# Neighbourhood attention in blocks of 4 rows by 16 columns, with its bias tables built inside the projection

**Profile.** How to read it: one execution, slowest core, us unless ns; L and a number is a source line. 1 busy time by engine, 2 the same in 40 slices (tenths; PEclk the granted TensorE clock), 3 DMA queues, 4 the chain that set the end, 5 groups by cost and what they waited for, 6 DMA issues and landing times. The chain is left out here.

```text
span 3303.7 us, 56520 instructions
## 1 busy us (share of the span) xinstructions
PE 3051.9 (92%) x19637; PEld 2649.4 (80%) x19637; DVE 1634.1 (49%) x3010; ACT 1361.7 (41%) x1942; POOL 923.4 (28%) x1022
## 2 busy tenths in 40 slices
PE   6999999699789999994999679999999999999798
PEld 5888887588768888884778579989999989999587
DVE  5111111466577777773443655555555555556244
ACT  4000000477567777773222334433444434445232
POOL 1311110355367777772211310000100001100000
PEclk9999999799999999997999879999999999999899
DMA  4222211533254444433333446666765666766332
GB/s 150 83 74 74 74 61 49 160 119 94 65 178 142 142 155 129 136 123 117 129 118 112 153 144 201 207 209 203 215 221 190 215 204 204 220 211 229 109 133 84
DMA packets 296436, 481.74 MB, mean 146 GB/s; under 512 B 40702, under 2 KB 227070, under 8 KB 286078
## 3 DMA queue, kind: packets, MB, share of 16 engines
q1 hardware_dynamic: 277886, 442.43, 39.7%
q0 software_dynamic: 9216, 33.56, 4.4%
q10 hardware_dynamic: 9216, 4.20, 0.4%
HBM read 386.10 MB, written 94.04 MB: 145 GB/s over the span
## 5 line engine op out<-in xcount | busy, mean ns | idle before, releaser
L2138 DVE TENSOR_TENSOR ex_w_lo<-gate_w_st,ex_w_hi 128x2048 fp32r<-128x2048 f32 x192 | 440.1, 2293 | 350.0 <-ACT ex_w_hi L2074 350.0
L2239 PE MATMUL ex_gu_ps<-ex_xt_hi,ex_w_hi 128*128 128x256 f32 x2048 | 574.2, 280 | 15.6 <-PE ex_y_ps L2260 11.0
L2241 PE MATMUL ex_gu_ps<-ex_xt_hi,ex_w_lo 128*128 128x256 f32 x2048 | 574.1, 280 | 0.0
L2240 PE MATMUL ex_gu_ps<-ex_xt_lo,ex_w_hi 128*128 128x256 f32 x2048 | 573.9, 280 | 0.0
L2074 ACT ACTIVATE ex_w_hi<-gate_w_st 128x2048 fp32r<-128x2048 f32 x192 | 367.5, 1915 | 319.2 <-PE ex_y_ps L2260 173.7
L2239 PEld LDWEIGHTS ex_gu_ps<-ex_xt_hi,ex_w_hi 128*128 128x128 f32 x2048 | 386.3, 189 | 22.5 <-issue 22.5
L2241 PEld LDWEIGHTS ex_gu_ps<-ex_xt_hi,ex_w_lo 128*128 128x128 f32 x2048 | 386.2, 189 | 0.0
L2240 PEld LDWEIGHTS ex_gu_ps<-ex_xt_lo,ex_w_hi 128*128 128x128 f32 x2048 | 386.1, 189 | 0.0
L362 PE MATMUL pr_out<-pr_h_hi,pr_w_all 128*128 128x512 f32 x1024 | 321.5, 393 | 14.4 <-DVE pr_h_lo L291 8.5
L1116 DVE CUSTOM_DVE_ANT_0 df_probs<-df_s_ps,df_bias,df_nmax 128x512 f32<-128x512 f32 x384 | 272.1, 747 | 114.8 <-PE df_s_ps L1171 91.4
L2059 POOL DMA_INDIRECT h_res<-ex_y,ex_tokens_out x32 | 51.0, 1595 | 983.2 <-DVE ex_y L2171 935.5
(11 more groups left out here) (258 smaller groups left out, 5865.5 us busy)
## 6 DMA issues: line engine op xcount, KB each, us to landing
df_bias<-alibi SPq DMA_DIRECT2D x64, 1024.0 KB, 5.0
gate_w_st<-in_w_gate SPq DMA_DIRECT2D x64, 1024.0 KB, 5.2
gate_w_st<-in_w_up SPq DMA_DIRECT2D x64, 1024.0 KB, 5.4
gate_w_st<-in_w_down SPq DMA_DIRECT2D x64, 1024.0 KB, 5.0
feat_t<-pr_stage SPq DMA_DIRECT2D x64, 256.0 KB, 2.4
pr_wst<-in_w_in SPq DMA_DIRECT2D x12, 1024.0 KB, 6.3
pr_xt<-in_x SPq DMA_DIRECT2D x16, 512.0 KB, 4.1
v_tok<-pr_stage SPq DMA_DIRECT2D x32, 256.0 KB, 2.0
```

What stands on the lines that cost most here:

```text
L2138: dve.tensor_tensor(w_lo[r][:, :], w_st[r][:, :], w_hi[r][:, :].bitcast(F32), ALU.subtract).then_inc(wlo_ready, 1)
L2239: pe.matmul(dst, hi[:, k, cols], xt_hi[:, k, :], start=(k == 0), stop=False)
L2240: pe.matmul(dst, hi[:, k, cols], xt_lo[:, k, :], start=False, stop=False)
L2241: mm = pe.matmul(dst, lo[:, k, cols], xt_hi[:, k, :], start=False, stop=(k == KB - 1))
```

**Old kernel.**

| what | before |
|---|---|
| time, median of three | 3300.84 us |
| the profiled execution, its own time | 3305.64 us |
| its span | 3303.7 us |
| TensorE busy | 3051.9 us (92%) |
| VectorE busy | 1634.1 us (49%) |
| ScalarE busy | 1361.7 us (41%) |
| GpSimd busy | 923.4 us (28%) |
| neighbourhood, 700 to 760 us: TensorE, VectorE, ScalarE, GpSimd busy of 60 us | 57.79, 39.21, 43.64, 28.02 us |
| GpSimd's product of 128x128, and of 128x512 (next stage), mean | 456 ns, 1346 ns |
| ScalarE's exponential of 128x512 and its read of the sum, mean | 713 ns, 190 ns |
| VectorE's bias and maximum of 128x512, mean | 691 ns |

**Reference program.**

```python
def neighbourhood_attention(q, k, v, rpb):
    rows = S // GRID_W                      # 32 rows of 64 columns
    kh = min(NA_KH_MAX, rows)               # 8 rows of keys
    ...
    kblk = np.clip(np.arange(ncb) * NA_COL_BLOCK - NA_KW // 2, 0, GRID_W - NA_KEY_COLS)
    kcol = kblk[:, None] + np.arange(NA_KEY_COLS)
    cstart = np.clip(qcol - NA_KW // 2, 0, GRID_W - NA_KW)
    kc = kcol[:, None, :]
    col_ok = (kc >= cstart[..., None]) & (kc < cstart[..., None] + NA_KW)
    dc = np.clip(kc - qcol[..., None] + NA_KW - 1, 0, 2 * NA_KW - 2)
    ...
    def row(r):
        rs = jnp.clip(r - kh // 2, 0, rows - kh)
        ...
        s = jnp.einsum('bnqhd,brnjhd->bhnqrj', q_r, k_b).astype(jnp.float32)
        s = jnp.where(mask, s + bias[None], -jnp.inf)
        pr = jax.nn.softmax(s, axis=(-2, -1))
        o = jnp.einsum('bhnqrj,brnjhd->bnqhd', pr.astype(v.dtype), v_b)
```

**Patch.** Queries are taken in units of 4 rows by 16 columns for two heads (again 128 partitions and 128 steps). The keys of a unit are 11 rows by 32 columns (352), or 8 rows by 32 (256) for the first and last group of rows, one quarter of the units. The probabilities are transposed in three blocks (two at the edges), and the values take as many products. The queries of a pair are no longer prepared step by step: GpSimd makes the high and low parts of a whole pair, in 32 instructions on 64 partitions (16 of 128 elements and 16 of 384), and a table with the row mask (1056 elements). This stands before the first step for pair 0 and in the middle of the loop of one pair for the next. All steps are unrolled. The biases, padded with the mask value, are mirrored and turned inside `project`, and the stage `bias_tables` is gone. The attention output is stored by units, and `mix_out` gathers it with two more transfers for each tile.

```diff
-NA_KEYS = KH * GRID_W
+RB = 4
+CB = 16
+NCB = GRID_W // CB
+KCOLS = 2 * KW
+MID_ROWS = RB - 1 + KH
+TAB_ROWS = RB + KH
+KEY_COL = [min(max(CB * n - KW // 2, 0), GRID_W - KCOLS) for n in range(NCB)]
+TAB_OF = [0] + [1] * (NCB - 2) + [2]
...
+            pool.memset(pad[:, :, :], NEG).then_inc(pad_filled, 1)
+            pool.memset(mirror[:, :, :], 0.0).then_inc(mirror_ready, 1)
+            pool.wait_ge(mirror_ready, 1)
+            pool.affine_select(out=mirror[:, :, :], in_=mirror[:, :, :], compare_op=ALU.not_equal, fill=1.0, base=1 - CB,
+                               pattern=[[-CB, NA_HEADS], [1, CB]], channel_multiplier=1).then_inc(mirror_ready, 1)
...
+            def table_rows():
+                act.wait_ge(pad_filled, 1)
+                rows = na_rpb.rearrange("l h r c -> (l h r) c")
+                for v, (lo, hi) in enumerate(((NEAR, FAR), (NEAR, NC), (0, FAR))):
+                    act.dma_start(pad[:, v, SIDE + lo:SIDE + hi], rows[:, lo:hi]).then_inc(pad_in, 16)
+                act.wait_ge(pad_in, 16 * 3)
+                act.dma_start(rpb_rows, pad[:, :, :].rearrange("p v c -> p (v c)")).then_inc(pad_out, 16)
+                act.wait_ge(pad_out, 16)
+                act.wait_ge(squares, TILES)
+                for h in range(NA_HEADS):
+                    for v, first, wide, at in ((0, 0, ALL, 0), (1, CB, CB, ALL), (2, CB, CB, ALL + CB)):
+                        seen = bass.AP(rpb_rows.tensor, h * NR * 3 * WIDTH + v * WIDTH + first,
+                                       [[1, CB], [3 * WIDTH, NR], [1, wide]])
+                        act.dma_start(tab[h * CB:(h + 1) * CB, :, at:at + wide], seen).then_inc(mirrored, 16)
+            def table_out():
+                act.wait_ge(tab_ready, 3)
+                whole = na_tab.rearrange("h i s r c -> (h i) s r c")
+                for seg, col, first, wide in ((0, 0, ALL, CB), (0, CB, KCOLS, CB), (1, 0, CB // 2, KCOLS),
+                                              (2, 0, 0, CB), (2, CB, ALL + CB, CB)):
+                    act.dma_start(whole[:, seg, :, col:col + wide], tab[:, :, first:first + wide]).then_inc(tab_out, 16)
...
             for c in range(1, CHUNKS):
                 chunk_high(c)
+                if c == TAB_AT - 1:
+                    table_rows()
+                if c == TAB_AT + 2:
+                    table_out()
+            act.wait_ge(tab_out, 16 * 5)
...
+            with dve.Fori(2, first) as v:
+                for s in range(4):
+                    result(v, s)
+            for part in range(3):
+                dve.wait_ge(tab_turned, part + 1)
+                dve.tensor_copy(tab[:, part * NR // 3:(part + 1) * NR // 3, :].rearrange("p r c -> p (r c)"),
+                                turned[:, part, 0:NR // 3 * SPAN]).then_inc(tab_ready, 1)
+            with dve.Fori(first, 24) as v:
                 for s in range(4):
                     result(v, s)
...
             for c in range(1, CHUNKS):
+                if c == TAB_AT + 1:
+                    pe.wait_ge(mirrored, 16 * 3 * NA_HEADS)
+                    pe.wait_ge(mirror_ready, 2)
+                    pe.wait_ge(lo_ready, 2 * TILES)
+                    for part in range(3):
+                        pe.matmul(turned[:, part, 0:NR // 3 * SPAN], mirror[:, :, :].rearrange("p h i -> p (h i)"),
+                                  tab[:, part * NR // 3:(part + 1) * NR // 3, :].rearrange("p r c -> p (r c)"),
+                                  start=True, stop=True).then_inc(tab_turned, 1)
...
-    UNROLL = 4
+    GROUPS = ROWS // RB
+    UNITS = GROUPS * NCB
+    HALF = UNITS // 2
+    STEPS = PAIRS * UNITS
     LAG = 4
+    EARLY_ROWS = 2 * RB
+    CHUNKS = ((0, EARLY_ROWS), (EARLY_ROWS, ROWS))
+    SPLIT_AT = UNITS // 2
     with Parts(nc, "na") as m:
...
-        k_hi = [m.sb(f"k_hi{i}", [P, SEQ], F32R) for i in range(2)]
-        k_lo = [m.sb(f"k_lo{i}", [P, SEQ], F32R) for i in range(2)]
-
-        v_sb = [[m.sb(f"v_sb{i}{o}", [P, TILES - o, P]) for o in range(2)] for i in range(2)]
-        table = [m.sb(f"table{i}", [P, 2 * KH - 1, GRID_W]) for i in range(2)]
-        q_own = [m.sb(f"q_own{b}", [P, P]) for b in range(2)]
-        q_hi = [m.sb(f"q_hi{b}", [P, P], F32R) for b in range(2)]
-        q_lo = [m.sb(f"q_lo{b}", [P, P], F32R) for b in range(2)]
-        probs = [m.sb(f"probs{b}", [P, NA_KEYS]) for b in range(UNROLL)]
+        q_hi = [m.sb(f"q_hi{i}", [P, NCB, GROUPS, 2, RB * CB], F32R) for i in range(2)]
+        q_lo = [m.sb(f"q_lo{i}", [P, NCB, GROUPS, 2, RB * CB], F32R) for i in range(2)]
+        k_hi = [m.sb(f"k_hi{i}", [P, ROWS, GRID_W], F32R) for i in range(2)]
+        k_lo = [m.sb(f"k_lo{i}", [P, ROWS, GRID_W], F32R) for i in range(2)]
+        v_sb = [m.sb(f"v_sb{i}", [P, GROUPS, NCB, P]) for i in range(2)]
+        table = [m.sb(f"table{i}", [P, 3, TAB_ROWS, KCOLS]) for i in range(2)]
+        inside = [m.sb(f"inside{i}", [P, 3, MID_ROWS, KCOLS]) for i in range(2)]
+        outside = m.sb("outside", [P, MID_ROWS])
+        probs = [m.sb(f"probs{b}", [P, MID_ROWS * KCOLS]) for b in range(4)]
         nmax = [m.sb(f"nmax{b}", [P, 1]) for b in range(2)]
         sums = [m.sb(f"sums{b}", [P, 1]) for b in range(2)]
...

...
             def load(h):
+                if h >= 2:
+                    sp.wait_ge(biased, (h - 1) * UNITS)
+                    sp.wait_ge(pv_done, (h - 1) * UNITS)
                 if h >= 1:
+                    sp.wait_ge(k_lo_ready, 2 * h)
+                    sp.wait_ge(q_lo_ready, 4 * NCB * h)
+                for c in range(2):
+                    sp.dma_start(chunk(k_st, c), chunk(k_dram[h], c)).then_inc(k_loaded[c], 16)
+                    sp.dma_start(chunk(q_st, c), chunk(q_dram[h], c)).then_inc(q_loaded[c], 16)
...
             for h in range(PAIRS):
@@ -535,57 +601,55 @@
                 sp.wait_ge(alibi_ready, PARTS * (h + 1))
                 sp.dma_start(alibi[h], dist[:, :]).then_inc(alibi_stored, 16)
...
+            def queries(h, c):
+                rows = slice(*CHUNKS[c])
+                groups = slice(rows.start // RB, rows.stop // RB)
+                def piece(t, hh, n):
+                    return t[h % 2][hh * DH:(hh + 1) * DH, n, groups, hh, :].rearrange("p g (r i) -> p g r i", i=CB)
+                def raw(hh, n):
+                    whole = q_st[hh * DH:(hh + 1) * DH, :].rearrange("p (g r n i) -> p n g r i", r=RB, n=NCB, i=CB)
+                    return whole[:, n, groups, :, :]
+                done = 2 * NCB * (2 * h + c)
+                pool.wait_ge(q_loaded[c], 16 * (h + 1))
+                for hh in range(2):
+                    pool.wait_ge(q_hi_ready, done + NCB * hh)
+                    for n in range(NCB):
+                        pool.tensor_copy(piece(q_hi, hh, n), raw(hh, n)).then_inc(q_hi_ready, 1)
+                for j, hh in enumerate((1, 0)):
+                    pool.wait_ge(q_hi_ready, done + 2 * NCB)
+                    pool.wait_ge(q_lo_ready, done + NCB * j)
+                    for n in range(NCB):
+                        pool.tensor_tensor(piece(q_lo, hh, n), raw(hh, n), piece(q_hi, hh, n).bitcast(F32),
+                                           ALU.subtract).then_inc(q_lo_ready, 1)
+            def inside_rows(h):
+                pool.wait_ge(table_loaded[h % 2], 16 * 2 * RB * (h // 2 + 1))
+                pool.wait_ge(masked, 5)
                 pool.sem_inc(ticks, 1)
...
+            for i in range(2):
+                pool.memset(q_lo[i][0:DH, :, :, 1, :].bitcast(F32), 0.0).then_inc(zeroed[i], 1)
+                if i == 0:
+                    identity_steps(pool, ident, consts)
+                    pool.memset(outside[:, :], 0.0).then_inc(masked, 1)
+                    for hh in range(2):
+                        part = outside[hh * DH:(hh + 1) * DH, :]
+                        pool.wait_ge(masked, 2 * hh + 1)
+                        pool.affine_select(out=part, in_=part, compare_op=ALU.is_ge, fill=NEG, base=CB - 1,
+                                           pattern=[[CB, MID_ROWS]], channel_multiplier=-1).then_inc(masked, 1)
+                        pool.wait_ge(masked, 2 * hh + 2)
+                        pool.affine_select(out=part, in_=part, compare_op=ALU.is_ge, fill=NEG, base=CB * (KH - 1),
+                                           pattern=[[-CB, MID_ROWS]], channel_multiplier=1).then_inc(masked, 1)
+                    pool.wait_ge(masked, 5)
+                    queries(0, 0)
+                    inside_rows(0)
+                    queries(0, 1)
+            for n in range(STEPS):
+                h, g, _n = unit(n)
+                if n % UNITS == SPLIT_AT and h + 1 < PAIRS:
+                    for c in range(2):
+                        queries(h + 1, c)
+                    inside_rows(h + 1)
+                i = n % UNITS
+                if h == 0 and i % 3 == 0 and i // 3 < PARTS:
+                    i = i // 3
+                    pool.iota(dist[:, i * PART:(i + 1) * PART], pattern=[[-1, PART]], base=SEQ - P - i * PART,
```

(175 more changed lines are left out.)

280 lines of the change are left out of this document (61 added, 219 removed).

**Effect.** New time over old: 0.9749, so faster.

The changed kernel takes 3218.46 us (median of four, 3215.23 to 3222.58) against 3302.2 us for the kernel before, measured beside it. The ratio is 0.9749, with a 95% interval of 0.9737 to 0.9761: about 84 us, or 2.5%, faster.

A forecast was written before the change was run, and what follows sets the result against it. The prediction took TensorE to set the neighbourhood stage's pace. It took 80 and 29 us off and 2, 18, 14 and 3 back, so 72 us off, giving 3229 us, with a range of 3205 to 3258 us.

The forecast's parts named there:

- Step times: Neighbourhood stage, TensorE: inner step from 2.02 to 1.47 us, mean step 1.40 us, 80 us less over 128 steps.
- held at 1.15 us by ScalarE: Edge units of the neighbourhood stage: about 1.04 us of TensorE needed, but ScalarE holds them at some 1.15 us.
- The table stage: Before the neighbourhood stage: 29 us go; the replacement hides in the projection, except about 2 us of matmuls.
- the 2 us forecast for them: Projection: the matmuls replacing the table stage's work add about 2 us that does not hide.
- GpSimd's cost: Neighbourhood stage: a pair's queries and the masked table cost about 22 us on GpSimd.
- Both stalls of TensorE: ScalarE waits for GpSimd's distance parts: about 18 us more at the start, about 14 us more mid pair 0.
- little is lost: Later pairs: GpSimd has half a pair, some 22 us, and starts early, so its block costs little.
- The lower clock: Neighbourhood stage: idle TensorE at a lower clock after the stalls may add 3 us.
- The mis-sized term: Neighbourhood stage: what comes back at GpSimd and through the clock, 18, 14 and 3 us, against 80 us gained.
- 18, 14 and 3 us of new waits: Neighbourhood stage: added time at the start, in the middle of pair 0, and from TensorE's lower clock.

**Why the prediction was right, and where a term was off.**

3229 us was forecast and 3218.46 measured. The main cause of the gain is that TensorE has less to do in each step of the neighbourhood attention, and TensorE sets the step. In the traces an inner step went from 2.03 to 1.49 us. With TensorE alone given its 512 columns, four transposes and four value products back, the step was 2.04 us and the kernel took 3292.88 us, 74 us more than the changed one. With only the keys cut to 384 in the kernel before, its step was 1.52 us and it took 3242.85 us against 3300.0.

- **Step times.** 1.47 us was forecast for an inner step, 1.49 came. An edge unit (one quarter of the units, with 256 keys) was to need 1.04 us of TensorE and to be held at 1.15 us by ScalarE; it cost 1.03 us, so ScalarE did not hold it, and that step of the prediction was wrong, by about 4 us in all. The two misses partly cancel: over the steps 80 us were to be gained, and 81.0 were (127 steps of 2.02 us, 256.5 us, against 175.5 without waits). In the inner units VectorE and ScalarE stayed under TensorE, as forecast: from 680 to 720 us they were busy 29.19 and 30.75 of 40 us, and TensorE 38.32.
- **The table stage.** 29 us were forecast as gone, and the trace has 29.4 us. The changed kernel with its tables in a stage of their own took 3248.6 us, 30.1 us more. In the projection the six instructions of the three turning products stand from 222.4 us to about 224.4, the 2 us forecast for them. The projection ended 2.1 us later in the profiled execution, but it ended at 573.3 us as well in the kernel with the tables outside, so this end varies by as much as the term.
- **GpSimd's cost.** 22 us were forecast for the queries of a pair and the masked table, and the block took 19.7 us. Both stalls of TensorE were where the forecast put them, ahead of step 1 and in the middle of the first pair, in the wait of ScalarE for a part of the distance map that stands behind this block on GpSimd. They kept TensorE idle for 15.9 and 12.5 us. With the parts for the second one moved ahead in GpSimd's queue the kernel took 3207.64 us, although a new wait of 4.43 us came up for an output store; with those for the first one moved ahead, 3208.71 us. For the later pairs the forecast was that little is lost. The second and third pair lost 2.2 and 1.9 us, in a wait of TensorE for VectorE, whose split of the next keys takes longer while GpSimd makes the queries.
- **The lower clock.** 3 us were forecast for it. After the second stall the two steps in the timeline below take 2.80 and 1.88 us, where later ones take 1.49, which makes 1.7 us; after the first, the two steps near 613 us take 2.16 us each, where the same ones of a later pair take 1.16, which makes 2.0 us. So the term was of the right size (3.7 us).

```profile
652.27 0.90 PE L818 MATMUL na_t_ps<-na_ident,na_probs 128*128 128x128 f32 x3 [12.54 <-ACT na_probs L715]
...
654.10 0.64 PE L808 MATMUL na_s_ps<-na_k_hi,na_q_hi 128*128 128x352 f32 x1
...
656.90 0.64 PE L808 MATMUL na_s_ps<-na_k_hi,na_q_hi 128*128 128x352 f32 x1
...
658.78 0.41 PE L808 MATMUL na_s_ps<-na_k_hi,na_q_hi 128*128 128x352 f32 x1
```

The six value instructions take 1.49 us from 652.96 us and 0.83 us from 658.19 us, and the granted clock is 0.50 from 652 to 655 us and 1.00 from 680 us, so TensorE ran at the lower level (1.2 GHz) after it had idled and at 2.4 GHz later. This agrees with what the Trainium skill says in "TensorE: Matmul & The Clock Gate" (What's actually happening), that the default state is the throttled one and that activity releases it.

**The mis-sized term** is what comes back in the neighbourhood stage. The forecast took 128 smooth steps of 2.02 us for the kernel before and added 18, 14 and 3 us of new waits to the changed one, so the stage was to give 45 us; it gave 56.9. The new waits were sized about right: 39.6 us of waits and slow steps stand in the 215.1 us, and 35.6 of them in the first pair. But the kernel before had 11.5 us of its own (268.0 us less 127 times 2.02), and the change took them away. 10.8 of them are at the three pair boundaries, where TensorE waits 2.21 us each time for the low part of the next queries, which is prepared step by step; at the second and third boundary two slow steps follow, at a granted clock of 0.66. No run takes this preparation alone away, so the cause of these waits is read from the trace. The instructions of the low query part on GpSimd, from the trace of the kernel before (durations min/median/max, first and last start):

```profile
L569 POOL TENSOR_TENSOR na_q_lo<-na_q_own,na_q_hi x128: 452/462/2366, 612.3 to 882.7; 128x128 fp32r<-128x128 f32 x128
```

and VectorE, GpSimd and TensorE's score products at one boundary, with a wait of that kind:

```profile
744.67 2.29 DVE L647 SCALAR_TENSOR_TENSOR na_k_lo<-na_k_st,na_k_hi 128x2048 fp32r<-128x2048 f32 x1 [1.90 <-ACT na_k_hi L607]
...
744.91 2.37 POOL L569 TENSOR_TENSOR na_q_lo<-na_q_own,na_q_hi 128x128 fp32r<-128x128 f32 x1 [2.94 <-ACT na_q_hi L613]
...
747.33 0.50 PE L702 MATMUL na_s_ps<-na_k_hi,na_q_hi 128*128 128x512 f32 x1 [2.21 <-POOL na_q_lo L569]
750.49 0.78 PE L702 MATMUL na_s_ps<-na_k_hi,na_q_hi 128*128 128x512 f32 x1
```

A subtraction of 462 ns takes up to 2366 ns while VectorE splits the keys (2292 ns), and TensorE waits 2.2 us for it. The Trainium skill says in "SBUF — State Buffer" (Who interferes with whom) that VectorE and GpSimd share a pair of ports as an exclusive lock, and that a VectorE instruction with two SBUF inputs contends with GpSimd's reads. The trace agrees in the number: 2366 ns, the split's 2292 ns and little more. A second term was left out of the forecast: the stage ended 4.9 us earlier after its last unit (10.9 us instead of 15.8), with edge units as its last ones and half of the last pair's output already stored. Against that, `mix_out` began 2.2 us later, with three loads for each tile instead of one. No run took either part alone. The account of the 12 us between 56.9 and 45 closes: 1.0 from the steps, 6.0 from the waits (28.1 net and 0.9 at the start instead of 35) and 4.9 from the end. So the forecast came out close to the measured time partly because the waits of the kernel before and the end of the stage, both put at nothing, are small, and partly because the misses on the two kinds of step pull against each other.

**What to carry to other kernels.**

Where one engine sets the step, take the forecast of a resizing from the starts of its instructions in one step, and then compare whole stages, first instruction to last: the difference between that span and steps times step time is waiting that the change may remove as well as add. Work moved in blocks to an engine with much idle time costs little by its amount and much by its place in the queue: look for what a busier engine wants that stands behind the block. Both stalls here were of that kind, and each went for the most part when a few short instructions were moved ahead. Then read the rest of the trace again: with the second stall gone, TensorE waited 4.43 us one pair later, for an output store behind the last of those parts.

**What the runs showed that was not expected.**

- Moving the two groups of distance parts ahead gained 10.8 and 9.8 us by the medians (8 and 12 us by the ratios), each from a change of order alone, without any work taken away; the two were not run together.
- The exclusive hold between VectorE and GpSimd also stretches VectorE. Its key split of 128x1536 took 1757 ns in the middle of the first pair, where GpSimd had finished its subtractions, and 3998 and 3680 ns in the middle of the second and third, beside them. TensorE waited 1.68 and 1.36 us behind these two.
- The end of the projection moved between 570.67 and 574.69 us over the seven profiled executions, also among kernels with the same instructions ahead of it (572.78, 571.98, 572.43 and 574.69 us). A term of 2 us there can't be read from one pair of traces.
